# Moving the eight transfers that regroup q from GpSimd's queue into SyncE's, in an 8-core decoder layer

**Trace summary.** How to read it: one execution, slowest core, us unless ns; L and a number is a source line. 1 busy time by engine, 2 the same in 40 slices (tenths; PEclk the granted TensorE clock), 3 DMA queues, 4 the chain that set the end, 5 groups by cost and what they waited for, 6 DMA issues and landing times.

```text
span 441.6 us, 8672 instructions; the slowest of 8 cores (438.6 to 441.6 us)
## 1 busy us (share of the span) xinstructions
PE 402.2 (91%) x3454; PEld 364.7 (83%) x3454; DVE 331.2 (75%) x532; ACT 239.4 (54%) x419; POOL 62.9 (14%) x99
## 2 busy tenths in 40 slices
PE   2999999978988599999989999799888999999994
PEld 1789878968886278988968989799878999999993
DVE  1795579848568479555375749787999999999984
ACT  5775054033324284514558224454877999799921
POOL 0002020340303305460000130201004000000000
PEclk9996999999999699999999999989989999999999
DMA  5699704656365996309347061995799999999401
GB/s 175 243 282 244 233 7 144 143 140 225 100 199 151 313 322 201 148 9 288 135 135 225 0 233 21 335 320 191 232 322 327 345 318 334 331 325 343 180 1 48
DMA packets 30263, 91.28 MB, mean 207 GB/s; under 512 B 5200, under 2 KB 9168, under 8 KB 30096
## 3 DMA queue, kind: packets, MB, share of 16 engines
q1 hardware_dynamic: 26576, 79.36, 55.9%
q0 software_dynamic: 3648, 11.39, 8.8%
HBM read 83.81 MB, written 2.19 MB: 195 GB/s over the span
## 4 chain that ended last, share of the span: by engine, by line
PE 61%; DVE 8%; ACT 4%; issue 3%; DVEq 0%; ACTq 0%
PE ps L783 19%; PE ps L790 9%; PE ps L776 9%; PE ps L1007 7%; PE ps L1004 4%; PE ps L973 3%; DVE w_lo L1422 2%; PE ps L842 2%; PE ps L843 2%; PE ps L849 2%; PE ps L988 1%; ACT w_hi L1176 1%; ACT prob L1237 1%; DVE prob L1619 1%; ACT prob_first L1237 1%
## 5 line engine op out<-in xcount | busy, mean ns | idle before, releaser
L1422 DVE TENSOR_TENSOR w_lo<-w_raw,w_hi 128x1024 bf16<-128x1024 f32 (+1 forms) x110 | 127.8, 1211 | 11.9 <-ACT w_hi L1176 11.5
L1176 ACT ACTIVATE w_hi<-w_raw 128x1024 fp32r<-128x1024 f32 (+1 forms) x110 | 109.1, 1041 | 23.7 <-issue 13.8
L842 PE MATMUL ps<-x_hi,w_hi 128*128 128x342 f32 x144 | 48.4, 341 | 0.0
L843 PE MATMUL ps<-x_lo,w_hi 128*128 128x342 f32 x144 | 47.1, 331 | 0.0
L1007 PE MATMUL ps<-weightsT,n_hi 128*128 128x512 f32 (+7 forms) x256 | 46.9, 319 | 0.0
L1007 PEld LDWEIGHTS ps<-weightsT,n_hi 128*128 128x128 f32 x256 | 41.9, 190 | 4.5 <-issue 2.0
L783 PE MATMUL ps<-x_hl,w_hi 128*128 128x260 f32 x256 | 35.1, 288 | 0.7 <-DVE x_hl L1460 0.7
L783 PE MATMUL ps<-ff_hl,w_hi 128*128 128x260 f32 x256 | 34.6, 287 | 0.0
L783 PE MATMUL ps<-h_own,w_hi 128*128 128x260 f32 x176 | 27.0, 299 | 6.7 <-DVE u_all L1586 1.8
L783 PEld LDWEIGHTS ps<-x_hl,w_hi 128*128 128x128 f32 x256 | 31.7, 188 | 1.0 <-DVE x_hl L1460 0.8
L1189 ACT ACTIVATE low<-ps,g_mix 128x256 f32<-128x256 f32 x32 | 14.9, 471 | 32.0 <-PE ps L1004 32.0
(11 more groups left out here) (244 smaller groups left out, 735.4 us busy)
## 6 DMA issues: line engine op xcount, KB each, us to landing
w_raw<-in_w_units SPq DMA_DIRECT2D x126, 512.0 KB, 12.4
k_raw<-k_rot POOLq DMA_DIRECT2D x32, 128.2 KB, 5.9
n_raw<-in_x_keys_n SPq DMA_DIRECT2D x8, 512.0 KB, 11.0
x_raw<-in_x_keys_t SPq DMA_DIRECT2D x7, 513.0 KB, 11.9
x_own<-in_x_own_t SPq DMA_DIRECT2D x1, 1032.0 KB, 16.2
w_raw<-in_w_first SPq DMA_DIRECT2D x4, 256.0 KB, 7.1
out_u_t<-u_all POOLq DMA_DIRECT2D x1, 576.0 KB, 4.9
out_k_t<-k_own POOLq DMA_DIRECT2D x4, 130.0 KB, 4.3
```

The source lines that it names most:

```text
L842: pe.matmul(out, hi_[:, w], x_hi[:, c, kt], start=kt == 0, stop=False)
L843: mm = pe.matmul(out, hi_[:, w], x_lo[:, c, kt], start=False, stop=False)
L1176: act.activation(w_hi[HI[j]][:, part], w_raw[RAW[j]][:, part], ACT.Copy).then_inc(s_whi, 1)
L1422: dve.tensor_tensor(w_lo[RAW[j]][:, part], w_raw[RAW[j]][:, part], w_hi[HI[j]][:, part].bitcast(F32), ALU.subtract).then_inc(s_wlo, 1)
```

**Old kernel.**

- time, median of 3 runs: 444.5 us (442.71 to 445.29)
- the profiled execution's own time: 443.37 us
- its span, slowest core (all cores): 441.6 us (438.6 to 441.6)
- granted clock of TensorE, all cores: 0.970 to 0.979
- busy: TensorE, VectorE, ScalarE, GpSimd: 402.2, 331.2, 239.4, 62.9 us
- bytes moved: 91.28 MB, mean 207 GB/s
- q regrouped, from issue to landing: median 8.5 us

**Reference program.**

```python
h = _rms_norm(x, p['g_mix'], RMS_EPS)
z = h @ p['w_in']                                   # u, q, k, v and two gates
q = _rope(z[..., OFF_Q:OFF_K].reshape(B, T, N_HEADS, 2, HEAD_DIM), pos)
k = _rope(z[..., OFF_K:OFF_V].reshape(B, T, N_HEADS, 2, HEAD_DIM), pos)
...
s = jnp.einsum('bqhcd,bkhcd->bhcqk', q, k).astype(jnp.float32) * (HEAD_DIM ** -0.5)
p = jax.nn.softmax(s, axis=-1)
a = p[:, :, 0] - lam * p[:, :, 1]                   # two maps per head
o = jnp.einsum('bhqk,bkhe->bqhe', a.astype(v.dtype), v)
...
x = x + merged @ p['w_o']
x = x + jnp.square(jax.nn.relu(h2 @ p['w_up'])) @ p['w_down']
```

**Change tried.** The function that issues the eight transfers moves from GpSimd's program to SyncE's, with its wait for the rotated q. GpSimd issued it between the regrouping of the third and the fourth pair of keys; SyncE issues it behind its second load of normalised rows and ahead of its third. The transfers themselves, their semaphore and those who wait for it are the same.

```diff
@@ SyncE
+            def shuffle_queries():
+                sp.wait_ge(s_qr, 2)
+                for hh in range(2):
+                    for m in range(2):
+                        for x in range(2):
+                            src = slice(HD * hh + HALF * m, HD * hh + HALF * m + HALF)
+                            dst = slice(HD * m + HALF * x, HD * m + HALF * x + HALF)
+                            sp.dma_start(q_raw[dst, hh], q_r[src, x]).then_inc(s_qshuf, 16)
+
...
                 c = -(-(kt + 1) * D * 4 // (KT * CH * 4)) - 1
                 sp.wait_ge(s_k, NC * (PAIRS - 1) + c + 1)
                 sp.dma_start(n_raw[:, kt], t_in["x_keys_n"][kt]).then_inc(s_xin[kt], 16)
+                if kt == 1:
+                    shuffle_queries()
                 if kt in (0, 2, 4, 6):
                     load(N1 + kt // 2)
@@ GpSimd
-            def shuffle_queries():
-                pool.wait_ge(s_qr, 2)
-                for hh in range(2):
-                    for m in range(2):
-                        for x in range(2):
-                            src = slice(HD * hh + HALF * m, HD * hh + HALF * m + HALF)
-                            dst = slice(HD * m + HALF * x, HD * m + HALF * x + HALF)
-                            pool.dma_start(q_raw[dst, hh], q_r[src, x]).then_inc(s_qshuf, 16)
-
...
             shuffle_keys(2)
-            shuffle_queries()
             shuffle_keys(3)
```

**Predicted.** The prediction hung the stage's end on the loads, with DMA engines full from 140 to about 166 us. Of up to 6.8 us from earlier scores about 0.2 us would be left: 444.5 - 0.2 = 444.3 us, range 441.6 to 447.0.

**After the run.** The edit cost 1.1% of the run time.

| | before | after |
|---|---|---|
| time, median (lowest to highest), 4 runs each | 444.39 us (442.71 to 445.29) | 449.79 us (448.63 to 450.04) |
| ratio | | 1.0109, 95% interval 1.0089 to 1.013 |
| span of the profiled execution, slowest core (all cores) | 441.6 (438.6 to 441.6) | 448.2 (440.2 to 448.2) |
| mean span of its 8 cores | 440.1 | 444.2 |
| q regrouped, median from issue to landing | 8.5 us | 2.3 us |

The change costs about 5 us. The slowest core of the profile after is core 5, whose TensorE ends the last key product at 143.83 us; the slowest of before, core 4, at 142.17.

What follows compares the result with a forecast made beforehand.

Steps and rivals of the forecast that it cites:

- the early scores: First scores on TensorE: with q landing near 141 to 142 they start at 142.2, up to 6.8 us earlier and at full clock.
- The wait of 6.79 us ahead of the first scores: TensorE behind the last key product, to 148.96 us: read as waiting for the last q transfer, which takes 10.0 us.
- the size of the delay: SyncE's loads behind the eight issues: third load goes out near 138.7 instead of 134.6, loads land about 2 us later.
- the hole: Start of the DMA stretch full from 140 to about 166 us: not made up, 0.52 MB of q fill only part.
- the sum: Whole kernel: of 6.8 us about 0.2 us are left, 444.5 - 0.2 = 444.3 us.
- the slack at the join: Sixth and seventh blocks land near 157 instead of 155; ScalarE normalises from 156.55, so gate products are released hardly earlier than 159.03.
- strongest rival: Gate products: TensorE idles right before 159 us, low clock makes their 4 us cost about 3 more, 447.3 us; slower had 0.24.

**Why the prediction was wrong.**

The forecast was next to no difference, 444.3 us (441.6 to 447.0): SyncE's loads would land 2 us late, and the early scores would pay for it. Measured were 449.79 us against 444.39, a ratio of 1.0109 (1.0089 to 1.013).

**The main cause.** SyncE's loads go out late, and the DMA engines are less than half busy for that time just ahead of a stretch that they limit. In the changed kernel the third block of rows is issued 5.8 us later (5.8 to 7.0 over the cores), counted from the end of the last key product, and between 138 and 146 us the DMA engines move under 90 GB/s where they moved about 300. It was shown by holding the same loads by one wait, with q left to GpSimd: ratio 1.0106 (1.004 to 1.0172), the same loss as far as that interval can tell, with the blocks of rows reaching ScalarE at nearly the same times. With the eight transfers issued by ScalarE and SyncE untouched the ratio was 1.0001 (0.9976 to 1.0026), and with SyncE issuing them one block of rows and one weight unit later 1.0042 (1.0015 to 1.0069). No run has early scores with punctual loads or the reverse, so what the early scores add or save is read from traces alone.

**What the prediction had right.** The wait of 6.79 us ahead of the first scores was for q; with q early the scores started at once, at full clock. That the moved issues would push back every load behind them, that the DMA engines are full from there to about 166 us, and that the gates' eviction behind the seventh block of rows is where it meets TensorE: all of this is in the trace after. The chain goes from that block's transfer (to 162.06 us) over ScalarE's eviction (163.14) to the gate product (163.54).

**The step that failed: the size of the delay.** The prediction took 0.43 us for one issue by SyncE, the time of a 512 KB weight load, and 3.4 us for eight. One of these smaller transfers of 65 KB took 0.58 us as a median and 1.39 at most, and the eight 5.87 us. The third block therefore slipped by 5.8 us and not by 4. Then the prediction let the queued q data fill part of the hole and wrote 2 us for the landings. In the traces the fifth block reached ScalarE 6.9 us behind the last key product before (149.06 - 142.17) and 10.2 us after (154.06 - 143.83): 3.3 us later. The seventh, on which the sum hung, landed 14.1 us behind it before (156.28) and 18.2 after (162.06): 4.1 us later, and 4.9 us on average over the eight cores.

**The step that failed: the slack at the join.** The prediction let a 2 us delay of the sixth and seventh block nearly vanish, since it put the landing of both near 155 by their median of 12.2 us, while ScalarE took them up from 156.55. The seventh itself landed at 156.28, only some 1.3 us before its turn. With 4.1 us of delay nothing was left: it was taken up at 162.08, the third gate product started 2.9 us later against the last key product (19.7 against 16.9 us), and the early scores bought almost nothing. VectorE, ScalarE's exponentials and the gates' eviction stand in a fixed order with the blocks of rows: VectorE read the first scores 10.2 us behind the last key product, where it had read the late ones 10.7 us behind it.

**The other side came true in part.** The prediction named as its strongest rival that TensorE would idle right ahead of the gate product instead of ahead of the scores, and that the low clock would fall there, 447.3 us. It did: behind 3.51 us of idling the third gate product took 3.48 us against 2.03, at a granted clock of 0.57 from 164 to 167 us, which is near the lower of its two levels (1.2 of 2.4 GHz). That adds 1.5 us on this core; on the cores of that execution the same product took from 2.0 to 3.8 us. So the rival's mechanism was right but came on top of a larger delay, which the prediction had not combined with it. With SyncE issuing the eight transfers one block and one weight unit later the low clock was most of what was left: on the slowest core the third gate product started no later than before (16.4 against 16.9 us behind the last key product), but took 3.81 instead of 2.03 us behind 3.69 us of idling.

**The sum.** For the two slowest cores, whose spans differ by 6.6 us: 1.6 us from before the stage, which isn't the change's; 2.9 us from the late blocks; 1.5 us from the low clock. This is 6.0, the whole difference at the first transposes (166.86 - 160.89). Over all 8 cores the first product of softmax maps with rows starts 4.0 us later (175.6 against 171.6 us on average, of which 0.7 us are there at the last key product), and the spans are 4.1 us longer: what is lost is lost in this stage. Of the other 3.3 us the start of the third gate product is 1.7 (17.5 against 15.8 us behind the last key product), and its longer time 0.8 (2.79 against 2.03 us). The remaining 0.8 comes behind it, where on five cores a later gate product waits for its weight unit. These shares are read from one execution of each kernel and not isolated by a run.

**More than one place waits.** With the gates' eviction moved ahead of the sixth and seventh block in the changed kernel, the gate product no longer waited for it, and the kernel still took 448.4 us (ratio 1.0096, 1.0063 to 1.0128): a gate product further on waited 3.85 us, until 0.09 us behind the last semaphore update of its weight unit (168.86 and 168.77 us). The trace names no releaser for it; that it waited for the unit is read from this coincidence, which is the same 0.09 us at the gate product before it.

**Issuing and moving are two costs.** The Trainium skill, "DMA: Bandwidth & Descriptors", section "Issuing engines are not separate DMA queues", has transfers of SyncE, ScalarE and GpSimd run on the same 16 engines and interleave, whoever issued them. The runs agree: beside the loads q took 8.5 us from GpSimd's queue and 7.2 from ScalarE's, and with the loads held back 2.2 us from GpSimd's and 2.3 from SyncE's. The same section holds the time to initiate a transfer for usually small relative to the transfer. Here it was a quarter of it: 0.58 us of SyncE for one, beside 2.3 us from issue to landing, and the eight in a row held the queue for 5.87 us; the measurement decides.

**What to carry to other kernels.**

Before work is put into a queue that feeds a saturated stretch, ask what the queue would have handed over in that time: a few microseconds in which the DMA engines are half empty ahead of a stretch that they limit come back in it, even if the transfers put there are small and urgent. Here a hold of 5.8 to 7.0 us came back as 4.1 us of the mean span. Ask too who reads the early result, and what stands ahead of that in the reader's order: here the scores came early and were read at nearly the old time. Take the issue time from transfers of the same shape, not from a larger load beside them. If an early item must go first, let enough bytes be in flight ahead of it: 1 MB in front took the loss here from 1.1% to 0.4%.

**What the runs showed of the hardware.**

- Small transfers need not be cheaper to issue. SyncE took 0.575 to 1.389 us for one transfer of 65 KB within the on-chip memory and, in the kernel before, 0.43 us as a median for 512 KB of rows; ScalarE 0.597 to 1.322 us, GpSimd 0.50 us.
- The landing time of q hung on the traffic beside it, not on the queue: 2.2 us (GpSimd, loads held) and 2.3 us (SyncE, loads behind the eight), against 8.5 us (GpSimd) and 7.2 us (ScalarE) beside the loads. The Trainium skill, "DMA: Bandwidth & Descriptors", section "Anatomy of one DMA", fits a GpSimd transfer by 2.0 us plus its bytes at 436 GB/s; for 65 KB this gives an estimate of 2.15 us, and the 2.2 us measured with the loads held agree.
- A gate product for which TensorE waited with no named releaser started 0.09 us behind the last piece of its weight unit: 168.77 and 168.86 us, 160.97 and 161.07 us in one trace, 168.66 and 168.75 us in another.
